# Six merge groups put ahead of the last turning, and the retention states taken out of PSUM one place earlier in VectorE's order

## The diff under test

`evict` moves from VectorE's step i = 26, 46, 66 (between the casts of x and the scaling of the keys) to the step before, i = 25, 45, 65, behind the rotation of that step's keys. TensorE issues the first six groups of the merge ahead of the retention's last turning instead of behind it; the merge then goes on with the seventh. No instruction is added or removed, and each waits for the same events as before.

```diff
@@ dve_p1, for i in range(72)
-            if i in (26, 46, 66):
-                evict(i // 20)
             if 0 <= i - 1 < 64 and not own(i - 1):
                 k_scale(i - 1)
             if i < 64 and not own(i):
                 k_rope(i)
+            if i in (25, 45, 65):
+                evict(i // 20)
             if 0 <= i - 6 < 64:
                 k_sum(i - 6)
@@ pe_p2
             if i < 15:
                 turned_pairs(i + 1)
                 turned_queries(i + 1)
+        pe_first4(pe)
         turned_outputs(pe, free2, 15)
@@
+    def pe_first4(pe):
+
+        merge_groups(pe, groups4[:6])
+
     def pe_p4(pe):
-        for kind, n in groups4[:128]:
+        merge_groups(pe, groups4[6:128])
+        output_groups(pe)
+
+    def merge_groups(pe, groups):
+        for kind, n in groups:
             c, b = n // 4, n % 4
...
+    def output_groups(pe):
         pe.wait_ge("w_out", "in")
         for b in range(NOB):
```

## The program it belongs to

```python
h = rms_norm(x, g_mix)
proj = h @ w_in
c_q, c_kv, k_rope, q_r, k_r, v_r, g_r, gate_logits = jnp.split(proj, split_idx, axis=-1)
o_a = mla_attention(c_q, c_kv, k_rope, positions, ...)
y_a = o_a.astype(x.dtype) @ w_mla_out
q_r, k_r = rope(q_r), rope(k_r)                # 8 heads of 64
ret = bidirectional_retention(q_r, k_r, v_r, ret_decay_fwd, ret_decay_bwd)   # v: 8 heads of 128
ret = _rms(ret)
o_b = silu(g_r) * ret
y_b = o_b @ w_ret_out
gates = sigmoid(gate_logits)
merged = gates[..., :D] * y_a + gates[..., D:] * y_b
x = x + merged @ w_out
h2 = rms_norm(x, g_ffn)
gate, up = jnp.split(h2 @ w_gate_up, 2, axis=-1)
x = x + (silu(gate) * up) @ w_down
```

## Where the time went without the edit

| | before |
| --- | --- |
| time, median of 3 runs | 2580.84 us (2580.14 to 2582.94) |
| the profiled execution's own time | 2576.77 us |
| its span (core 4, the slowest; cores 2564.1 to 2575.0) | 2575.0 us |
| busy PE / ACT / DVE / POOL | 91% / 58% / 44% / 14% |
| mean granted clock of TensorE, share of full speed | 0.966 |
| share of the chain that ended last, PE / DVE / ACT / POOL | 67% / 11% / 7% / 5% |
| stage 1, by the timeline | to about 544 us |
| last turning of the retention, by the timeline | 1844.49 us |

### One profiled run, no edit

The page is one execution under the profiler, slowest core; times in us unless marked ns, Lnnn a source line. Parts: engine busy times, 40 slices in busy tenths (PEclk is TensorE's granted clock), DMA queues, the critical chain, the costliest instruction groups (busy, mean ns, idle before and its releaser), DMA issues.

```text
span 2575.0 us, 36708 instructions; the slowest of 8 cores (2564.1 to 2575.0 us)
## 1 busy us (share of the span) xinstructions
PE 2338.5 (91%) x11834; PEld 1048.6 (41%) x11834; DVE 1124.9 (44%) x1655; ACT 1500.1 (58%) x2191; POOL 358.9 (14%) x428
## 2 busy tenths in 40 slices
PE   1687888969999999999999999888799999999998
PEld 0343444424334334443343334444444444444443
DVE  2677776765233424342433214566433361322313
ACT  1665665649999999999999993455311241011010
POOL 0031221300000000000000004477400001011110
PEclk8798998979999999999999999999899999999999
DMA  8344435212110101010101201000321335243536
GB/s 194 131 139 157 151 130 165 71 52 66 31 46 25 50 17 64 10 57 17 63 9 51 50 1 33 17 1 16 70 43 29 46 103 50 21 46 30 48 36 149
DMA packets 126328, 160.11 MB, mean 62 GB/s; under 512 B 76592, under 2 KB 79168, under 8 KB 125248
## 3 DMA queue, kind: packets, MB, share of 16 engines
q1 hardware_dynamic: 52864, 120.74, 14.6%
q0 software_dynamic: 73280, 37.03, 11.5%
HBM read 185.58 MB, written 8.66 MB: 75 GB/s over the span
## 4 chain that ended last, share of the span: by engine, by line
PE 67%; DVE 11%; ACT 7%; issue 6%; POOL 5%; DMA 4%; SPq 0%; DVEq 0%; ACTq 0%; POOLq 0%
PE psum L82 35%; PE psum L1018 14%; PE psum L1006 14%; ACT pt L1029 4%; DMA xs<-xT 3%; DVE rec L1069 2%; POOL gS L1174 1%; PE psum L990 1%; POOL rr L1220 1%; POOL OBt L1225 1%; POOL Qr L1181 1%; DMA xr<-xR 1%; DVE y L1480 1%; DVE rr L1483 1%; DVE Kh L1043 1%
## 5 line engine op out<-in xcount | busy, mean ns | idle before, releaser
L1029 ACT ACTIVATE pt<-psum 128x1024 bf16<-128x1024 f32 x1024 | 952.1, 1138 | 59.0 <-PE psum L1006 49.3
L1018 PE MATMUL psum<-pt,Vp 128*128 128x512 bf16 x2048 | 614.9, 381 | 0.6 <-ACT pt L1029 0.6
L1006 PE MATMUL psum<-OA,Kh 96*128 96x512 bf16 x1024 | 309.6, 383 | 14.2 <-DVE Kh L1043 10.8
L1006 PE MATMUL psum<-QTodd,Kh 96*128 96x512 bf16 x1024 | 307.0, 380 | 5.8 <-DVE Kh L1043 5.4
L1018 PEld LDWEIGHTS psum<-pt,Vp 128*128 128x128 bf16 x2048 | 165.9, 97 | 299.0 <-issue 204.6
L1741 ACT ACTIVATE f<-psum 128x512 f32<-128x512 f32 x88 | 52.5, 597 | 350.9 <-PE psum L82 350.9
L1069 DVE RECIPROCAL rec<-psum 64x512 f32<-64x512 f32 x32 | 107.4, 3355 | 271.8 <-PE psum L1018 271.5
L1043 DVE SCALAR_TENSOR_TENSOR Kh<-psum,gg,rkb 64x1024 bf16<-64x1024 f32 x64 | 81.6, 1276 | 310.9 <-PE psum L990 310.4
L82 PE MATMUL psum<-x1n,wgu 128*128 128x512 bf16 x960 | 208.5, 379 | 0.0
L82 PE MATMUL psum<-wvall,xgb 128*128 128x512 bf16 x768 | 178.9, 382 | 0.5 <-DVE qr L848 0.2
L1754 DVE TENSOR_TENSOR actT<-psum,f 128x512 bf16<-128x512 f32 x88 | 60.8, 692 | 237.1 <-PE psum L82 237.1
(11 more groups left out here) (242 smaller groups left out, 2993.1 us busy)
## 6 DMA issues: line engine op xcount, KB each, us to landing
xs<-xT SPq DMA_DIRECT2D x192, 256.0 KB, 3.9
xr<-xR SPq DMA_DIRECT2D x64, 512.0 KB, 4.1
rkb<-rkd SPq DMA_DIRECT2D x64, 384.0 KB, 3.2
yT<-f SPq DMA_DIRECT2D x32, 256.0 KB, 3.7
wgu<-wgu POOLq DMA_DIRECT2D x30, 256.0 KB, 5.8
w<-w POOLq DMA_DIRECT2D x8, 512.0 KB, 7.4
wgu_c<-wgu POOLq DMA_DIRECT2D x14, 256.0 KB, 5.7
wdn<-wdown POOLq DMA_DIRECT2D x16, 224.0 KB, 6.2
```

The lines of the kernel that those rows point to most:

```text
L1006: m = pe.e.matmul(pair3(e)[:, i * 512:(i + 1) * 512], lhsT=Kh2[h % 2][:, kt * 128:(kt + 1) * 128], rhs=QT(h)[0:96, qb * TB:(qb + 1) * TB], ...
L1018: m = pe.e.matmul(po3(u), lhsT=Vp[:, kt, (h % 2) * 64:(h % 2) * 64 + 128], rhs=pt3[n % 3][:, i * 512:(i + 1) * 512], start=(kt == 0), stop ...
L1029: a.activation(out=pt3[n % 3][:], in_=pair3(("s", n))[:], func=AF.Exp).then_inc(*C.inc("exp", n))
```

## A guess before measuring

The prediction took TensorE, idle while waiting for another engine, to bound every place touched. Stage 1's 11 us and the merge's 3 us were summed to 14 to 15 us less, 2566 us, range 2560 to 2574.

## Measured

New time over old: 0.9951, so close to no change.

The changed kernel takes 2566.84 us, median of 4 runs (2564.86 to 2572.70), against 2580.49 us for the kernel before on the same chip: ratio 0.9951, 95% interval 0.9938 to 0.9964. That is 13.7 us less, or 12.6 us by the ratio.

The account below looks back on a forecast made before the run.

Parts of the forecast that it names:

- TensorE goes on 6 us sooner at the first eviction: Stage 1, first eviction: it starts near 243.2 instead of 249.2 us, so TensorE's 7.98 us wait shrinks by 6 us.
- VectorE's delayed query sums take back 1 us there: Stage 1, first eviction: the sums of queries pushed back on VectorE cost perhaps 1 us of the gain.
- 3 us at the second eviction, and 2.5 us of TensorE's clock: Stage 1, second eviction: wait of 4.38 us falls by 3 us; eight matmuls leave the lower clock, about 2.5 us.
- Half a microsecond at the third: Third eviction, moved one step earlier like the others: gives 0.5 us.
- Together 11 us in stage 1: Stage 1: sum of the three evictions' gains, the clock's gain and the queries' loss, 11 us.
- The later stages just start sooner: Stages after stage 1: they keep their length and start earlier, so stage 1's 11 us stays won.
- The rival by which the move only trades places: Stage 1: VectorE paces it, evictions only change places; with held-back turning and fallen clock 5 us lost, 2586 us; slower 0.02.
- The merge gives 3 us: Last turning: six groups fill 7.33 us idle, hold the turning back 2.7 us, seventh group starts sooner; 3 us won.
- The fallen clock: Behind the last turning: in a new idle stretch of 4 us TensorE's clock may fall again, costing up to 2 us.

## Afterwards

### Why the prediction was right

The forecast was 2566 us within 2560 to 2574, and the kernel takes 2566.84. The main cause of the gain is that TensorE, which the rest of stage 1 waits for, was held at the first product of every new group of 16 tiles by an eviction that VectorE did too late in its order. With the eviction moved alone and the merge left as it was, the kernel took 0.9954 of its time before (0.9939 to 0.9968), about 12 to 13 us less, and stage 1 went from 440.5 to 427.4 us, median of the cores.

Step by step:

- *TensorE goes on 6 us sooner at the first eviction.* Right: the stretch across it went from 17.46 to 11.39 us, 6.07 less, on every core. The Trainium skill says in "PSUM — Partial Sum Buffer", section "Engine vs sequencer instructions", that VectorE's queue is strictly first in, first out. The trace agrees: the eviction started at 242.27 us, as the rotation ended (242.35), and ended TensorE's wait at 245.45, while in the kernel before the same instruction stood behind the query sums and two casts until 249.23, though the products it reads had ended near 235.5.
- *VectorE's delayed query sums take back 1 us there.* They took back nothing that the traces show: from that step's latents to the next step's the time went from 18.45 to 11.97 us, median of the cores, 6.5 less. On the slowest core, 4, it was 5.7 less; the difference to 6.07 lies in matmuls that ran longer at the lower clock, not in a wait for VectorE.
- *3 us at the second eviction, and 2.5 us of TensorE's clock.* Right in the wait: 3.11 us (12.18 to 9.07). With it the granted clock of core 4 over the next 4 to 5 us went from 0.50 to 1.00 (the level of 1.2 GHz to that of 2.4), and eight matmuls from 3.62 to 1.89 us; from step to step it was 13.91 us there and is 8.25, so 5.66 less, against 5.5 forecast. But core 4, from which the 2.5 us was read, was one of the two slowest cores in this step: the eight matmuls took 2.39 to 3.62 us on the eight cores before, and by the median the step went from 12.95 to 8.25 us, 4.7 less, of which 1.6 is the clock.
- *Half a microsecond at the third.* 0.8 (13.82 to 13.04); with the evictions moved alone, 0.6.
- *Together 11 us in stage 1.* 12.5 (440.5 to 428.0); the three places above give 12.0. That the sum came this close is in part luck, as the query sums' 1 us and the 0.9 us too much of the clock had opposite signs.
- *The later stages just start sooner.* Right: the attention took 1005.7 us before, 1005.8 with the evictions moved alone. The rival by which the move only trades places, since VectorE paces stage 1, is out: the move takes no work from VectorE, and stage 1 became 13 us shorter by it alone. VectorE's work is not free either: with two of the three evictions left out of the changed kernel, 6.0 us of its work, stage 1 became 3.0 us shorter, and at the second place 1.1 us, close to the 1.27 us that TensorE still waits there.
- *The merge gives 3 us.* 2.7 was measured, from the retention's last product to the first output group (204.0 to 201.3), and 2.6 with the merge groups moved alone. The two parts of it were mis-sized, and the errors made up for each other, which is luck. The six groups were to take 10 us and hold the turning back by 2.7; they ran in about 9.1, as TensorE had been working right up to them and came to the full clock sooner (the first 16 matmuls over a gate's weights took 3.62 us, where behind the idle time they had taken 4.16), and held it back by 1.5 (8.49 to 9.99). So the seventh group started 4.4 us sooner (19.27 to 14.88), where 3.3 had been forecast. The fallen clock took 1.7 us of that (16 matmuls in 5.30 in place of 3.62 us). The prediction had allowed up to 2 us for it, but beside its own 3.3 us a gain of 3 leaves room for only 0.3.

The 7.33 us of idle time could have given more than 2.7. With four groups ahead of the turning and two behind it, the turning was not held back, the wait behind it fell from 4.28 to 0.83 us, the clock stayed at its full level, and the stretch took 198.1 us, 5.9 less than before the change.

What stays open: the pieces add up to 15 us (12.5 in stage 1 and 2.7 at the merge), and the time moved by 12.6 to 13.7, no more than with the evictions moved alone (2577.1 to 2564.0 us), which was not run side by side with the whole change. So the merge's share is shown by the traces and not by the time. The stretch from the first output group to the end reads 2.2 us longer after the change, but it differs by 13 us between the cores of one execution, and in three other kernels with merge groups put ahead it read 535.6, 536.5 and 540.0 us, against 535.7 before; no run tells whether the change has a part in it.

The Trainium skill says in "ScalarE: Activation LUTs", section "What ACT_TABLE_LOAD costs", that a load of a function table takes about 1283 ns and comes with a drain of about 1380 ns. Here the load took 1.28 us, and the first sigmoid started 1.30 us after the load's start (1838.25 to 1839.55); no such drain lies between the two, nor between the copy before and the load (0.13 us). The forecast used the 1.3 us of the trace.

### What to carry to other kernels

When the busiest engine waits for a short instruction of a half-idle one, ask what stands before that instruction in its engine's order and since when its inputs have been there; moving it forward costs nothing if what it pushes back has slack, as the query sums had here. Count with a wait also the slow matmuls behind it, which at one place here added 1.6 us to 3.1 us of wait; and read such a size from all cores, as one core gave 2.5. When independent work is put into a gap, put in as much as the gap holds and keep the rest for the next gap: the last groups cost more in front of the thing that others wait for than they gave.

### What the runs showed of the hardware that had not been expected

One wait of 1.90 us left TensorE at its full level: with two of the three evictions left out of the changed kernel, the products behind it ran at once (0.60 us for four) and eight matmuls took 1.89 us, on every core. Two waits of 1.90 and 1.91 us with 1.0 us of work between them did not: in the kernel after the change the granted clock of core 4 over the next 5 us was 0.50 and the same matmuls took 3.62 us (3.16 to 3.62 on the eight cores). Another pair, 1.84 us and 0.83 us with some 4.1 us of work between (four merge groups ahead of the turning), left it at full level again: 16 matmuls took 3.61 us. In the 4.1 us of idle time behind the turning, with six groups ahead of it, the granted clock still reads 1.00; it is over the 3.2 us of work behind it that it reads 0.60. The granted clock of these stretches (core 4, first of the kernel before, then of the kernel after; the columns are the stretch and its length, the busy us and instructions of PE, PE's weight loads, DVE, ACT and POOL, the granted clock, the share of the DMA engines, GB/s):

```profile
397.90:402.20 4.30, 0.00 (x0) 0.00 (x0) 4.12 (x8) 1.66 (x7) 0.00 (x0) 0.84 0.56 171
402.30:407.10 4.80, 4.80 (x16) 1.91 (x17) 1.25 (x2) 1.17 (x2) 0.00 (x0) 0.50 0.17 66
```

```profile
394.60:399.00 4.40, 4.40 (x25) 2.16 (x26) 4.16 (x9) 1.54 (x6) 0.00 (x0) 1.00 0.42 117
245.50:250.50 5.00, 5.00 (x17) 2.06 (x18) 4.04 (x10) 3.32 (x10) 1.11 (x2) 0.50 0.00 0
1837.10:1841.20 4.10, 0.00 (x0) 0.00 (x0) 0.69 (x1) 3.95 (x6) 0.64 (x1) 1.00 0.86 157
1841.30:1844.50 3.20, 3.20 (x9) 1.20 (x10) 0.03 (x1) 0.31 (x1) 0.00 (x0) 0.60 1.04 200
```
